# Scan and out-projection in one block, with the scan norm's inverse formed on four rows

**Trace summary.** How to read it: one execution, slowest core, us unless ns; L and a number is a source line. 1 busy time by engine, 2 the same in 40 slices (tenths; PEclk the granted TensorE clock), 3 DMA queues, 4 the chain that set the end, 5 groups by cost and what they waited for, 6 DMA issues and landing times. The chain is left out here.

```text
span 2500.9 us, 49063 instructions
## 1 busy us (share of the span) xinstructions
PE 2427.3 (97%) x19131; PEld 2272.8 (91%) x19131; DVE 1645.1 (66%) x2832; ACT 1048.8 (42%) x1707; POOL 11.5 (0%) x43
## 2 busy tenths in 40 slices
PE   7999999999998999999999999999999999999998
PEld 5998999898976999999999989988999679999997
DVE  7872684565857687278478538726667677846854
ACT  5541452343553454145255315424246435533532
POOL 0000000000000000000000000000000000000000
PEclk9999999999998999999999999999999989999999
DMA  8246335622232224633233553364121431332331
GB/s 299 79 136 212 111 97 183 190 70 72 77 125 88 68 68 123 220 103 95 82 85 85 156 189 98 111 211 149 56 77 52 142 96 53 86 97 79 101 86 61
DMA packets 398242, 285.67 MB, mean 114 GB/s; under 512 B 18273, under 2 KB 396439, under 8 KB 397702
## 3 DMA queue, kind: packets, MB, share of 16 engines
q1 hardware_dynamic: 397676, 283.36, 37.6%
q10 hardware_dynamic: 410, 0.18, 0.0%
HBM read 271.71 MB, written 11.79 MB: 113 GB/s over the span
## 5 line engine op out<-in xcount | busy, mean ns | idle before, releaser
L347 PE MATMUL PS<-f_xH,f_wqH 128*128 128x288 f32 x2224 | 659.2, 296 | 3.1 <-issue 3.0
L347 PE MATMUL PS<-f_xL,f_wqH 128*128 128x288 f32 x2224 | 656.1, 295 | 0.0
L347 PE MATMUL PS<-f_xH,f_wqL 128*128 128x288 f32 x2224 | 654.0, 294 | 0.0
L347 PEld LDWEIGHTS PS<-f_xH,f_wqH 128*128 128x128 f32 x2224 | 416.7, 187 | 6.0 <-issue 5.4
L347 PEld LDWEIGHTS PS<-f_xH,f_wqL 128*128 128x128 f32 x2224 | 418.8, 188 | 0.0
L347 PEld LDWEIGHTS PS<-f_xL,f_wqH 128*128 128x128 f32 x2224 | 417.6, 188 | 0.0
L347 PE MATMUL PS<-f_actH,f_wqH 128*128 128x288 f32 x1408 | 323.7, 301 | 1.3 <-DVE f_wqL L987 1.3
L347 PE MATMUL PS<-f_actL,f_wqH 128*128 128x288 f32 x1408 | 315.3, 295 | 0.0
L347 PE MATMUL PS<-f_actH,f_wqL 128*128 128x288 f32 x1408 | 315.2, 295 | 0.0
L746 DVE SCALAR_TENSOR_TENSOR xT<-PS,modT,xT 128x288 f32<-128x288 f32 (+1 forms) x80 | 41.4, 517 | 366.4 <-PE PS L347 366.4
L347 PEld LDWEIGHTS PS<-f_actH,f_wqH 128*128 128x128 f32 x1408 | 230.1, 189 | 27.0 <-issue 25.0
(11 more groups left out here) (515 smaller groups left out, 4236.9 us busy)
## 6 DMA issues: line engine op xcount, KB each, us to landing
wslot<-in_ffn_w_in SPq DMA_DIRECT2D x176, 512.0 KB, 5.0
masks<-in_w_mod SPq DMA_DIRECT2D x42, 1536.0 KB, 6.7
wslot<-in_ffn_w_out SPq DMA_DIRECT2D x64, 384.0 KB, 4.1
wslot<-in_w_in SPq DMA_DIRECT2D x48, 512.0 KB, 4.8
wslot<-in_ffn_w_out SPq DMA_DIRECT2D x64, 320.0 KB, 3.4
setup<-in_w_mod SPq DMA_DIRECT2D x6, 1536.0 KB, 13.7
wslot<-in_w_out SPq DMA_DIRECT2D x16, 512.0 KB, 4.6
dec<-in_cache_attn_k SPq DMA_DIRECT2D x16, 384.0 KB, 4.0
```

Of the source, the lines that this page charges most:

```text
L347: ins = e.matmul(outs[j], w, x_hl[j][part], start=(start and w is wh and part == 0), stop=(stop and w is wl), skip_group_check=True)
```

**Starting point.**

| what | value |
|---|---|
| time, median of 3 runs | 2498.16 us (2496.95 to 2504.33) |
| profiled execution | 2502.71 us, span 2500.9 us |
| TensorE busy | 2427.3 us, 97% of the span |
| VectorE busy | 1645.1 us, 66% |
| ScalarE busy | 1048.8 us, 42% |
| granted TensorE clock, mean | 0.986 of full speed |

**Reference program.**

```python
def token_mixers(h, st_ssd, ...):
    ...
    y, ssd_new = ssd_chunked(xs, dt, A, ...)
    y = y + lp['ssd_d'][:, None] * xs
    y = y.reshape(Bsz, L, SSD_INNER) * jax.nn.silu(z)
    y = rmsnorm(y.reshape(Bsz, L, SSD_GROUPS, SSD_INNER // SSD_GROUPS),
                lp['ssd_norm_w'].reshape(...)).reshape(Bsz, L, SSD_INNER)
    ...
    mix = jnp.concatenate([y, o, att], axis=-1) @ lp['w_out']

x = x + mod[:, 5] * mix
```

**Patch.** The two blocks become one, so each engine goes on with the out-projection when its own waits allow. The five ready groups' low parts are all formed ahead of the last four batches' new states, and TensorE multiplies them for output tiles 0 and 1 behind its last scan work. The sums of squares of both groups and both halves are taken together, as four matmuls with 32 columns of ones each, so that they fill one bank: four strips of 32 partitions x 288 tokens. One root and one reciprocal act on that bank's tile; four matmuls with one row of ones each spread the four rows over 128 partitions again (banks 0 to 3), and ScalarE copies them to the tile from which the norm multiplies. The rounds of banks are turned by two pairs (`out_bank`), so tiles 2 and 3 take banks 0 to 3.

```diff
             def tok(c):
                 return (slice(c * P, (c + 1) * P), P) if c < NCH else (slice(SEQ, T), TS)
 
+            ORDER = READY + [0, 1, 2]
+            y_inv = xc[:, 3, 0:HALF]
+
+            def out_bank(d):
+                return 2 * ((d + 2) % 4)
+
             with nc.Block(no_gpsimd_drain=True) as block:
                 @block.sync
                 def _(e):
...
                     e.dma_start(O["ssd_p"][bass.ds(l, 1), 0].rearrange("a (j t) p n -> (t p) (a j) n", t=2), stT[:])\
                         .then_inc(ssd_stored, 16)
                     e.wait_ge(sem("rows_stored"), 32)
+                    for n in range(u_out + 2, u_ffn2 + 2):
+                        load_unit(e, n)
+                    e.wait_ge(ssd_stored, 16 * (NB + 1))
 
                 @block.gpsimd
                 def _(e):
-                    e.memset(qbd[:], 0.0).then_inc(sem("qbd_zero"), 1)
-                    e.memset(ST[:, 0, :], 0.0).then_inc(sem("ssd_zero"), 1)
-                    e.memset(PTd[:, :, 0:PNEW], 0.0).then_inc(sem("dec_pt_zero"), 1)
+                    e.memset(qbd[:], 0.0).then_inc(sem("dec_zeroed"), 1)
+                    e.memset(ST[:, 0, :], 0.0).then_inc(sem("dec_zeroed"), 1)
+                    e.memset(PTd[:, :, 0:PNEW], 0.0).then_inc(sem("dec_zeroed"), 1)
 
                 @block.tensor
                 def _(e):
...
                         if 1 <= c < NCH:
                             e.wait_ge(sem("ssd_state"), 2 * c)
                         if c == 0:
-                            e.wait_ge(sem("ssd_zero"), 1)
+                            e.wait_ge(sem("dec_zeroed"), 2)
                         for h in range(SH):
                             j, h2 = divmod(h, 2)
                             o = PS[h2 * 64:(h2 + 1) * 64, 6, j * n:(j + 1) * n]
...
                         turn_ktok(t)
                         if t == 1:
                             turn_tails()
-                    def y_sums(h):
-
-                        for g in range(SG):
-                            ins = e.matmul(PS[:, 4 + 2 * h + g, 0:HALF], ones[:], halves(xc[:, 2 * g, :])[:, h, :],
-                                           start=True, stop=True)
+                    def y_sums():
+
+                        e.wait_ge(sem("y_summed"), NP_)
+                        for m in range(2 * SG):
+                            g, h = divmod(m, 2)
+                            ins = e.matmul(PS[32 * m:32 * m + 32, 7, 0:HALF], ones[:, 0:32],
+                                           halves(xc[:, 2 * g, :])[:, h, :], start=True, stop=True,
+                                           tile_position=(0, 32 * m))
                         ins.then_inc(sem("y_sumsq"), 1)
 
                     for k in range(NKB):
...
                     outputs(4)
                     local(4)
                     e.wait_ge(sem("ssd_exps"), NK)
-                    e.wait_ge(sem("y_summed"), 3)
-                    y_sums(0)
                     new_states(1)
                     e.wait_ge(sem("ssd_state"), 2 * NCH)
                     e.wait_ge(sem("dec_o_kept"), 2)
                     for j in range(NJ):
                         ins = e.transpose(PS[:, 1, j * P:(j + 1) * P], ST[:, NCH % 2, j * P:(j + 1) * P], ident[:])
                     ins.then_inc(sem("st_turned"), 1)
+                    e.wait_ge(sem("y_kept"), NP_)
+                    y_sums()
+
+                    def out_weights(n):
+                        return [x[n % 2].rearrange("p (k n) -> p k n", k=DT) for x in out_w]
+
+                    def mix_parts(kt):
+                        return [(halves(mix_tile(0, kt))[:, h, :], halves(mix_tile(1, kt))[:, h, :]) for h in range(2)]
+
+                    def part(d, kts):
+
+                        n = u_out + d // 2
+                        e.wait_ge(w_split, n + 1)
+                        w = out_weights(n)
+                        for kt in kts:
+                            if d == 0:
+                                e.wait_ge(sem("mix_parts"), ORDER.index(kt) + 1)
+                            ins = products(e, [PS[:, out_bank(d) + h, 0:HALF] for h in range(2)],
+                                           [x[:, kt, (d % 2) * P:(d % 2 + 1) * P] for x in w],
+                                           mix_parts(kt), kt == ORDER[0], kt == ORDER[-1])
+                        if kts[-1] == ORDER[-1]:
+                            ins.then_inc(group_done, 1)
+
+
+                    def spread_inverses():
+
+                        e.wait_ge(sem("y_normed"), 1)
+                        e.wait_ge(sem("ssd_new"), NB)
+                        e.wait_ge(sem("stT_kept"), 1)
+                        for m in range(2 * SG):
+                            r = slice(32 * m, 32 * m + 1)
+                            ins = e.matmul(PS[:, m, 0:HALF], ones[r, :], y_inv[r, :], start=True, stop=True,
+                                           tile_position=(32 * m, 0))
+                        ins.then_inc(sem("y_sumsq"), 1)
+
+                    part(0, READY)
+                    e.wait_ge(sem("y_rooted"), 1)
+                    part(1, READY)
+                    spread_inverses()
+                    e.wait_ge(sem("y_spread_kept"), 2 * SG)
+                    for d in range(2, 4):
+                        part(d, READY)
+                    for d in range(4):
+                        part(d, ORDER[DT - 3:])
+                    for d in range(4, DT - 2):
+                        e.wait_ge(sem("mix_added"), d - 3)
+                        part(d, ORDER)
+
+                    def last_part(d, h):
+
+                        n = u_out + d // 2
+                        e.wait_ge(w_split, n + 1)
+                        e.wait_ge(sem("mix_added"), d - 3)
+                        w = out_weights(n)
+                        for m, kt in enumerate(ORDER):
+                            if d == DT - 2 and h == 1 and m == 3:
+                                e.wait_ge(sem("mix_added"), 5)
+                                tail_sums(e, "out_")
+                            ins = products(e, [PS[:, out_bank(d) + h, 0:HALF]],
+                                           [x[:, kt, (d % 2) * P:(d % 2 + 1) * P] for x in w],
+                                           [mix_parts(kt)[h]], kt == ORDER[0], kt == ORDER[-1])
+                        ins.then_inc(group_done if h else sem("out_first_done"), 1)
+
+                    for h in range(2):
+                        for d in range(DT - 2, DT):
+                            last_part(d, h)
 
                 @block.scalar
                 def _(e):
...
                         e.wait_ge(sem("y_gated"), p + 1)
                         e.activation(xc[:, 0:NJ, s], zT[:, :, s], ACT.Square).then_inc(sem("y_squares"), 1)
 
-                    def y_root(h):
-
-                        e.wait_ge(sem("y_sumsq"), h + 1)
-                        for g in range(SG):
-                            e.activation(halves(xc[:, 3 + g, :])[:, h, :], PS[:, 4 + 2 * h + g, 0:HALF], ACT.Sqrt,
-                                         scale=float(SG) / SI, bias=epsc[:])
+                    def y_root():
+
+                        e.wait_ge(sem("y_sumsq"), 1)
+                        e.activation(y_inv, PS[:, 7, 0:HALF], ACT.Sqrt, scale=float(SG) / SI, bias=epsc[:])\
+                            .then_inc(sem("y_rooted"), 1)
 
                     e.preload_act_table(ACT.Exp)
                     for k in range(NKB + 2):
...
                         e.wait_ge(sem("dec_neg_max"), 1)
                         e.activation(Sd[:, j, :], Sd[:, j, :], ACT.Exp, scale=-1.0, bias=nmaxd[:, j:j + 1],
                                      accum_out=rsumd[:, j:j + 1]).then_inc(sem("dec_exps"), 1)
-                    e.wait_ge(sem("dec_pt_zero"), 1)
+                    e.wait_ge(sem("dec_zeroed"), 3)
                     for j in range(NJ):
                         e.wait_ge(sem("dec_pt_turned"), j + 1)
                         for m in range(2):
...
                     for kt in READY[2:]:
                         e.activation(mix_tile(0, kt), mix[:, kt, :], ACT.Copy).then_inc(sem("mix_hi"), 1)
                     squares(NP_ - 1)
-                    y_root(0)
+                    y_root()
                     e.wait_ge(sem("st_turned"), 1)
                     e.activation(stT[:], PS[:, 1, 0:SI].rearrange("p (j n) -> p j n", n=P), ACT.Copy)\
                         .then_inc(sem("stT_kept"), 1)
                     out_hi(e, u_out + 1)
+                    e.wait_ge(sem("y_sumsq"), 2)
+                    for m in range(2 * SG):
+                        g, h = divmod(m, 2)
+                        e.activation(halves(xc[:, 5 + g, :])[:, h, :], PS[:, m, 0:HALF], ACT.Copy)\
+                            .then_inc(sem("y_spread_kept"), 1)
+                    for kt in ORDER[len(READY):]:
+                        e.wait_ge(sem("y_normed"), 5)
+                        e.activation(mix_tile(0, kt), mix[:, kt, :], ACT.Copy).then_inc(sem("mix_hi"), 1)
```

(147 more changed lines are left out.)

**Outcome.** Change in run time: -0.24%.

The changed kernel takes 2494.16 us (median of 16 runs, 2487.05 to 2500.09) against 2500.16 us before (16 runs, 2496.72 to 2504.55): ratio 0.9976, 95% interval 0.9966 to 0.9986. That is 6.0 us, with 3.5 to 8.5 us in the interval. The two profiled executions differ by more, 2500.9 against 2487.7 us of span, in part because the one of before also ran stretches ahead of the seams at the lower clock (775 to 785 us at 0.63 and 0.69, 2000 to 2010 us at 0.67 and 0.65). So the seam between scan and out-projection is compared by itself, from the scan's last local product to the first output tile's addition.

A forecast was written before the change was run, and what follows sets the result against it. TensorE, busy 97% of the span, bounds the kernel. Per layer 5.7 + 1.7 + 1.0, about 8.4 us, less 3.4 to 4 added back, leaves 4.5, 9 us in all: 2489.2 us, range 2484.5 to 2494.5.

The forecast's parts named there:

- the idle time between the two blocks: Seam between scan and out-projection, once per layer: TensorE idle 5.7 us, 11.4 us in all, to be filled with early products.
- the shorter reciprocal alone: Scan norm on VectorE: reciprocal from 7.36 to an estimated 1.9 us, bringing nothing alone but keeping the stall short.
- the narrow sums: Scan norm on TensorE: four narrow sums added, column tiles expected to overlap, 0.7 us; without overlap, 1.5 us more per kind.
- the spread of the four rows: Scan norm on TensorE: four spreading products added, estimated at 0.7 us.
- the stall behind it: Third output tile waits for banks that ScalarE must empty in four copies of about 0.45 us: 2.0 us.
- The step that failed: First out-projection products behind the gap: 1.0 us per layer lost to the lower clock, counted within the 8.4 us.
- 4.5 us per layer: Net saving at the seam: about 8.4 us on the path less 3.4 to 4 us added; 9 us in all.
- The way to be slower: Stall at the spread drops the clock, next two tiles at half rate: about 8 us lost per layer, some 2505 us; slower 0.04.
- faster by over 0.3%: Whole kernel: outcome of a time more than 0.3% below the kernel before, chance 0.58.
- within 0.3%: Whole kernel: outcome of a time within 0.3% of the kernel before, chance 0.38.

**Why the prediction was right in its mechanism and too high in its saving.**

- **What pays.** The prediction said that the idle time between the two blocks is won by multiplying the ready groups there. That held, and it is the main cause of the 6.0 us: with those products alone moved back behind the last new states, in one block and with the four-row norm kept, the kernel took 2506.72 us instead of 2494.16, more than the 6.0 us because the spread and its stall stay, and a wait of TensorE of 4.5 and 5.8 us returned in the two layers. In the changed kernel's first layer the first product comes 5.7 us after the scan's last local product, before the change 12.4.
- **What the short inverse brings.** It said that the shorter reciprocal alone brings nothing, since VectorE was done before the products wanted it. With the early products and the old wide norm the kernel took 2492.3 us; its ratio, 0.9968, lies within the changed kernel's interval. The reason holds for the old order only: in the new one the long reciprocals do leave TensorE a wait, 3.4 us per layer, and the 2.2 us of spread and stall are the price of avoiding it.
- **The terms added.** In the first layer the narrow sums took 0.69 us (0.7 forecast), the spread of the four rows 0.77 (0.7), and the stall behind it 1.44 (2.0). The column tiles overlap: the four narrow sums (eight records of 288 columns) took 0.69 us, where two wide sums (four records) of the kernel before took 1.13. The Trainium skill, "TensorE: Matmul & The Clock Gate", Part 3 on packing small matmuls, says that matmuls on different 32-wide tiles of the array run concurrently; this trace agrees, by these two numbers.
- **The step that failed.** The sum took 1.0 us per layer of lower clock in front of the first products as removed, and put no loss in its place, without a reason: it expected 4.5 us per layer, 9 in all, and 6.0 came. The lower clock stayed: 1.7 us lost in the first layer of the changed kernel and 3.4 in the second, 5.1 us in all. The seam became 3.8 and 2.6 us shorter; as an estimate from the same rows it would have been about 5.5 and 6.0 without that loss. That is more than 4.5, as the stall came out 0.6 us shorter, and as the sum left out that the first half's wide sums (1.13 us) also go, for a wait of 0.55 us. Before the change nearly half of the lowered stretch lay over idle time, where it cost nothing (795 to 800 us at 0.68 with TensorE idle, then 800 to 805 us at 0.64); in the changed kernel it lies over work of TensorE. This is read from one execution of each kernel; where the runs near the medians lose their time was not traced.
- **The way to be slower.** It named a clock drop drawn by the spread's stall, worth 8 us per layer. A drop follows the stall in the first layer only, and cost 1.7 us. With spread and stall left out (2487.05 us) a lowered stretch was there in both layers, so none is needed for it; that the stall drew the one behind it in the first layer is neither shown nor excluded.
- **The range and the chances.** 2494.16 us lies 0.3 us inside the upper end of 2484.5 to 2494.5, 5.0 us above the forecast: 3.0 us less was saved, and the kernel before took 2.0 us more (2500.16 us) than the 2498.16 that the sum started from. So close to the end, that it fell inside is partly luck. The outcome held likelier, faster by over 0.3% (0.58), did not come; the ratio of 0.9976 is within 0.3% (0.38). The 16 runs spread with the clock too: the five fastest average 2489.1 us at a mean clock of 0.990, the five slowest 2498.2 us at 0.985.

What draws the lowered stretches, at the scan's end or behind a stall, and whether more work for TensorE there would keep the clock up, was not tried and stays open.

**What to carry to other kernels.**

Where two blocks meet, look for work of the second that needs nothing from the last steps of the first, and put it on the engine that waits; its idle time in the row of waits is a first measure of what can come back (here 5.7 us per layer). Subtract the new dependences in full (here a stall for reused banks), and do not count a lowered clock near that stretch as removed only because the stretch is filled: here it still took 1.7 and 3.4 us. A shorter vector operation is worth only what the consumer waits for it in the new order.

**What the runs showed of the hardware that was not expected.**

TensorE's clock fell in the second layer of the changed kernel with almost no idle time before: one wait of 0.55 us, then narrow products that kept the engine busy for 4.45 of 5 us (2005 to 2010 us), and 0.50 for the whole of 2010 to 2015. The 1.44 us stall that came later, near 2023 us, was followed by no fall, while in the first layer the same stall was followed by one (0.66 from 800 to 805 us). The stretches behind the later stall:

```profile
2020.00:2025.00 5.00, 3.56 (x29) 2.94 (x29) 2.15 (x4) 1.32 (x4) 0.00 (x0) 1.00 1.00 332
2025.00:2030.00 5.00, 5.00 (x40) 5.00 (x39) 3.67 (x5) 1.83 (x3) 0.00 (x0) 1.00 0.25 83
```
